# Moving attention work to other places in a stream of expert gathers: one pair of heads every 7 gathers instead of 8

**Trace summary.** How to read it: one execution, slowest core, us unless ns; L and a number is a source line. 1 busy time by engine, 2 the same in 40 slices (tenths; PEclk the granted TensorE clock), 3 DMA queues, 4 the chain that set the end, 5 groups by cost and what they waited for, 6 DMA issues and landing times.

```text
span 2273.6 us, 27112 instructions
## 1 busy us (share of the span) xinstructions
PE 1837.2 (81%) x9656; PEld 1202.7 (53%) x9656; DVE 1265.5 (56%) x2864; ACT 894.5 (39%) x2391; POOL 860.1 (38%) x679
## 2 busy tenths in 40 slices
PE   7898888867787769756877766789888779887998
PEld 6774666635454426412344422445554456667997
DVE  4632558867777765565566666655654600433542
ACT  3121344333444433345365645523223421654443
POOL 1300333355556344343344543444333300024654
PEclk9999988867688889887888977999989879898999
DMA  7121999989999999999999999999999954013553
GB/s 259 53 66 37 367 386 417 412 347 411 397 354 420 418 417 417 417 416 413 396 418 418 418 419 415 419 419 418 418 419 415 377 168 134 12 47 139 186 185 111
DMA packets 114583, 726.17 MB, mean 319 GB/s; under 512 B 12945, under 2 KB 12945, under 8 KB 43153
## 3 DMA queue, kind: packets, MB, share of 16 engines
q0 software_dynamic: 73728, 536.90, 57.7%
q1 hardware_dynamic: 40720, 187.54, 21.8%
HBM read 720.20 MB, written 2.10 MB: 318 GB/s over the span
## 4 chain that ended last, share of the span: by engine, by line
PE 50%; DMA 23%; DVE 9%; ACT 7%; issue 6%; POOL 6%; SPq 0%; DVEq 0%; POOLq 0%; ACTq 0%; PEldq 0%
PE ps L895 49%; DMA arena<-in_experts,arena_u 19%; POOL arena L2047 4%; DVE arena L2398 3%; DMA arena<-in_w_ada 2%; DMA gtrow<-in_w_ada 1%; ACT arena L1722 1%; ACT sel L1718 1%; ACT L1718 0%; POOL r_high L2074 0%; ACT arena L1744 0%; POOL arena L2030 0%; DVE selu L2135 0%; ACT upper L1900 0%; DMA middle<-in_w_late 0%
## 5 line engine op out<-in xcount | busy, mean ns | idle before, releaser
L895 PE MATMUL ps<-arena 128*128 128x256 f32 (+4 forms) x6088 | 1288.2, 510 | 274.0 <-ACT arena L1722 235.9
L895 PEld LDWEIGHTS ps<-arena 128*128 128x128 f32 (+2 forms) x6088 | 758.2, 175 | 746.0 <-issue 331.6
L2047 POOL DMA_INDIRECT arena<-in_experts,arena_u x512 | 600.5, 1173 | 882.4 <-PE ps L895 790.7
L2398 DVE CUSTOM_DVE_ANT_0 arena<-arena 128x1024 f32<-128x1024 f32 x512 | 644.4, 1264 | 442.3 <-DMA arena<-in_experts,arena_u 432.2
L1718 ACT ACTIVATE sel<-sel 128x1 f32<-128x1 f32 x512 | 102.5, 200 | 688.2 <-DVE sel L2398 671.9
L2074 POOL TENSOR_TENSOR r_low<-middle,r_low 128x1024 fp32r<-128x1024 f32 x48 | 122.2, 2550 | 258.6 <-ACT r_low L1876 258.6
L1722 ACT ACTIVATE arena<-arena,sel 128x32 f32<-128x32 f32 x512 | 164.5, 321 | 16.8
L895 PE MATMUL ps<-r_low 128*128 128x256 f32 (+1 forms) x1104 | 141.5, 291 | 11.6 <-POOL r_low L2074 5.9
L895 PEld LDWEIGHTS ps<-r_low 128*128 128x128 f32 x1104 | 138.0, 195 | 15.1 <-POOL r_low L2074 6.7
L895 PE MATMUL ps<-arena,consts 128*32 128x512 f32 (+5 forms) x656 | 86.2, 443 | 46.9 <-POOL arena L2030 32.9
L1711 ACT ACTIVATE arena<-consts,arena 128x32 f32<-128x32 f32 x512 | 120.7, 308 | 0.0
(11 more groups left out here) (244 smaller groups left out, 1539.2 us busy)
## 6 DMA issues: line engine op xcount, KB each, us to landing
arena<-in_w_front SPq DMA_DIRECT2D x88, 512.0 KB, 3.6
middle<-in_w_late SPq DMA_DIRECT2D x18, 2048.0 KB, 8.0
arena<-in_w_qkv SPq DMA_DIRECT2D x48, 512.0 KB, 4.7
arena<-in_w_late SPq DMA_DIRECT2D x22, 1024.0 KB, 13.2
gtrow<-in_w_ada SPq DMA_DIRECT2D x32, 512.0 KB
arena<-in_w_late SPq DMA_DIRECT2D x30, 512.0 KB
arena<-in_experts,arena_u POOLq DMA_INDIRECT x512
arena<-in_w_ada SPq DMA_DIRECT2D x16, 512.0 KB, 10.5
```

The source lines that it names most:

```text
L895: return nc.tensor.matmul(out_, lhsT, rhs, start=start, stop=stop_, skip_group_check=skip)
L2047: nc.gpsimd.indirect_dma_start(ring[n % RING], None, a["experts"], bass.IndirectOffsetOnAxis(ap=idxq[:, i % 4, k:k + 1], axis=0),).then_in ...
L2398: nc.vector.tensor_tensor_reduce(r[:, 0:D], r[:, 0:D], xrep[k % 4], 1.0, 0.0, ALU.mult, ALU.add, dots[:, n % 8:n % 8 + 1]).then_inc(s["dot ...
```

**Old kernel.**

| | us |
|---|---|
| median of 3 runs | 2272.31 |
| lowest, highest | 2264.19, 2275.43 |
| the profiled execution's own time | 2275.43 |
| its span in the profile | 2273.6 |

**Computes.**

```python
def block(xb):                       # PEER, for each block of 128 tokens
    ...
    u = expert_down[idx]             # idx: 128 tokens x 8 heads x 16 experts
    v = expert_up[idx]
    act = jax.nn.gelu(jnp.einsum("td,thkd->thk", xb, u), approximate=False)
    return jnp.einsum("thk,thkd->td", (gate * act), v)

def stick_breaking_mixer(h, w_qkv, w_o):   # second block
    ...
    for q0 in range(0, s, SB_BLOCK):       # 128 queries at a time, keys up to them
        z = jnp.einsum('bthd,bshd->bhts', q[:, q0:end], k[:, :end]) * scale
        mask = s_pos < t_pos
        sp = jnp.where(mask, jax.nn.softplus(z), 0.0)
        rest = lax.cumsum(sp, axis=3, reverse=True)
        a = jnp.exp(jnp.where(mask, z - rest, -jnp.inf))
        outs.append(jnp.einsum('bhts,bshd->bthd', a, v[:, :end]))
    ...
    return o @ w_o

def second_block(...):
    ...
    x = x + gt_m * rms_norm(stick_breaking_mixer(h, ...), norm_g[i, 1])
    ...
    x = x + gt_f * rms_norm(swiglu_ffn(h, ...), norm_g[i, 3])
```

**Modification.** Five numbers of the placement and four offsets in `half_plan` change. The values begin at gather 270 instead of 269 and come every 1.5 gathers instead of 1.25. The pairs of heads begin at 282 instead of 280 and come every 7 gathers instead of 8, so the last begins at 331 instead of 336. Inside a pair "sp" comes 7 gathers behind its start instead of 8, "rs" 8 instead of 10, "ex" 12 instead of 13, "av" 14 instead of 16 and "oc" 15 instead of 18. The output projection starts at 347 instead of 354, the branch at 364 instead of 369. The feed-forward network and the places of the norms stay. No instruction, transfer, buffer or wait is added or taken away.

```diff
-VALUES_AT, PAIRS_AT, PAIR_PACE = 269, 280, 8
+VALUES_AT, PAIRS_AT, PAIR_PACE = 270, 282, 7
 PAIR_END = PAIRS_AT + PAIR_PACE * (AHP - 1)
-OUT_AT = PAIR_END + 18
-MIX_AT = OUT_AT + 15
+OUT_AT = PAIR_END + 16
+MIX_AT = OUT_AT + 17
 FFN_AT, FFN_PACE = 387, 5
...
     for j in range(KD):
-        pe.append((VALUES_AT + 5 * j // 4, "v", j))
+        pe.append((VALUES_AT + 3 * j // 2, "v", j))
         if j % 4 == 3:
-            act.append((VALUES_AT + 5 * j // 4 + 2, "v", j // 4))
+            act.append((VALUES_AT + 3 * j // 2 + 2, "v", j // 4))
     for i in range(AHP):
         at = PAIRS_AT + PAIR_PACE * i
-        pe += [(at, "q", i), (at + 1, "k", i), (at + 4, "sc", i), (at + 10, "rs", i)]
+        pe += [(at, "q", i), (at + 1, "k", i), (at + 4, "sc", i), (at + 8, "rs", i)]
         act += [(at + 3, "qk", i), (at + 5, "ab", i)]
-        dve.append((at + 8, "sp", i))
+        dve.append((at + 7, "sp", i))
         act.append((at + PAIR_PACE + 5, "ex", i))
-        pe.append((at + PAIR_PACE + 8, "av", i))
-        act.append((at + PAIR_PACE + 10, "oc", i))
+        pe.append((at + PAIR_PACE + 7, "av", i))
+        act.append((at + PAIR_PACE + 8, "oc", i))
```

**Predicted.** The prediction took DMA to bound the kernel where the change acts, with room on TensorE. It summed 2272.3 - 1.5 (values' hole) + 0.4 (denser pair stage) = 2271 us, no measurable change, 8 times in 10 between 2259 and 2280 us.

**Outcome.** The kernel now needs 0.78% more time.

| | before | after |
|---|---|---|
| median, us | 2268.3 (6 runs) | 2287.28 (6 runs) |
| lowest, highest | 2264.19, 2275.43 | 2283.09, 2289.76 |
| profiled execution, span | 2273.6 | 2289.4 |

The ratio is 1.0078, with a 95% interval of 1.0058 to 1.0098: slower by about 18 us (19 by the medians). "Before" was timed again beside it, so its median differs a little from the 2272.31 us above.

The account below looks back on a forecast made before the run.

Parts of the forecast that it names:

- DMA bounds the stage, and its rate is all that counts: Pair stage and output projection: transfers run at 418 and 408 GB/s, share 1.00 or more; only holes can be won.
- TensorE has room, a denser pair stage may cost a few tenths: Pair stage: TensorE busy 14.41 of 20 us, output projection 4.97; a denser pair stage adds 0.4 us.
- The values' hole of 3.1 us may lose half: Values stage: 354 against 418 GB/s over 20 us; spreading over 1.5 gathers instead of 1.25 may save 1.5 us.
- All of the earlier finish turns into a pause before the feed-forward stage: Pairs, output projection and branch end 5 to 7 gathers (14 to 19 us) earlier; feed-forward still starts at gather 387.
- The way to slower that the prediction named: Pair stage: late row sums return ring slots late, 3.1 us hole in each of 8 pairs, 2297 us; any slower outcome 0.06.

**Why the prediction was wrong.**

**The main cause.** The kernel became 18 us slower (2287.28 against 2268.3 us) because the work of a pair of heads, which goes in a loop over TensorE, ScalarE and VectorE, no longer fitted beside its gathers. The period of 7 gathers puts every second pair of heads on an odd gather, and the tighter places inside a pair (the row sums 8 gathers behind its start instead of 10, VectorE's part of the softplus 7 instead of 8) take the slack that could have borne part of that. TensorE sums gathers in twos, behind the odd ones; with an odd start the scores come behind one more pair of sums, and the sum of the gather that ScalarE weighs last before its softplus has to wait until that softplus is over. The ring of 8 buffers gets its places back later (the waits of the gathers' issues for TensorE grew from 109.8 to 127.5 us from 1120 to 1345 us), and DMA, which had moved 419 GB/s over the 180 us of the pair stage, fell to 360, 25 us of transfers. The number that shows it: with pairs as dense on average as in the changed kernel (8 and 6 gathers in turn) and all starts even the kernel took 2264.73 us, 0.9998 of before; the same kernel shifted by one gather, so that all starts were odd, took 2282.88 us, 1.0074 of before. That odd starts cost this much in tight places is shown; that they do it by the two ways named is read from the timelines.

**"DMA bounds the stage, and its rate is all that counts": right.** The last dot product of the gather stream moved by 18.0 us and the span by 15.8 us, and over the kernel before and nine variants the time followed the DMA rate of the stage in the main.

**"TensorE has room, a denser pair stage may cost a few tenths": this is the step that failed.** The term was 0.4 us; it measured 25 us of lost transfers. The room was read from shares of busy time, 14 of 20 us for TensorE, and from a chain of waits made of gathers. But TensorE's idle time was not free time. It lay inside a loop: k, ScalarE's copy, the scores, the softplus on ScalarE, VectorE's part, row sums, the next k. Every engine works it off in program order between the gathers' own work, and each idles while the next has its turn. That this loop was the thing at its limit in the changed kernel is shown by taking work out of it: with half of the matmuls of q and k left out the changed kernel took 2267.53 us, 1.0013 of before, so that 15 of the 18 us came back, though in the changed kernel TensorE was busy for only 126 of the 180 us. Its pairs start on the same gathers as those of the changed kernel, so the odd starts cost this much only where the loop has no room.

The trace of the kernel before held two hints. TensorE waited 51.3 us for ScalarE's weights from 1120 to 1345 us, in 13 waits of up to 5.9 us, the long ones behind a block of exponential and softplus:

```profile
PE ps L895 <- ACT arena L1722: 51.3, 13, 5.9
```

And its chain of waits wasn't made of gathers alone. From 1173 to 1213 us it ran through the loop, TensorE, the end of ScalarE's softplus, TensorE again (start us, us, what):

```profile
1173.31 17.05 PE ps L895 x88
1190.38 0.82 ACT arena L1767
1191.23 0.85 ACT arena L1769
1192.13 0.83 issue
1192.96 1.28 ACT L1772
1195.31 17.44 PE ps L895 x104
```

The prediction read only the pieces of gathers behind these. DMA still moved 419 GB/s in this stage: the ring of 8 buffers covered the waits.

**"The values' hole of 3.1 us may lose half": right in kind, more than forecast.** The stretch of 60 us around the values went from 396 to 414 GB/s, worth 2.6 us.

**"All of the earlier finish turns into a pause before the feed-forward stage": only in counts of gathers.** A pair took 23.0 us at 7 gathers, against 22.2 us at 8 before, so that in time nothing finished earlier.

**The way to slower that the prediction named was close in size, and too narrow in its cause.** It said that row sums behind a softplus with one gather of slack would open a hole of 3.1 us in each of 8 pairs, 2297 us; all outcomes slower by over 0.5% together had 6%. The loss was 25 / 8 = 3.2 us a pair on average, but that is partly luck: the first two pairs ran at the pace of before (2.88 and 2.84 us a gather against 2.86), the sixth at 4.01. The slack of these places is only one part: with the row sums alone put back, two gathers later, the kernel still took 2278.22 us (1.0051 of before), with 8 gathers from an even start the same tight places took 2264.56 us, no slower than before, and with the places of before the period of 7 still took 2276.22 us (1.0031 of before, 1.0006 to 1.0056). What the prediction didn't count was where the starts fall: with a period of 8 and the tight places, the shift of all pairs from gather 280 to 281 alone raised the ratio from 0.9988 to 1.0052.

**What stays open.** An odd start does at least three things, and no run parts them: a pair of sums ahead of the scores, a buffer held through ScalarE's block, and a wait of TensorE for GpSimd, which spreads the indices and weights of the next head of 16 gathers. This wait was 12.1 us in 5 waits with 8 gathers from an odd start and nothing from an even one, 8.9 against 4.3 us with 8 and 6 gathers in turn, and 5.2 us in the changed kernel against 2.3 before. So the odd start is shown as a cause, and how much of it goes by the sums in twos isn't. Nor does the number of odd starts give the size: four of them in the changed kernel cost as much as eight with 8 and 6 gathers in turn, where in every second pair the next pair's k also stands ahead of the row sums. How much of the 11 us of the tight places (2287.28 - 2276.22) belongs to which place is open too: putting the row sums back gave about 6 us and VectorE's part about 2, both with intervals that overlap that of the changed kernel. The granted clock isn't the cause: it was 0.84 in the stage before and 0.82 after, and 0.79 in the kernel with half of q and k, which took 2267.53 us.

The Trainium skill, page "PSUM — Partial Sum Buffer", section "Engine vs sequencer instructions", calls the queues of ScalarE, VectorE and GpSimd strict FIFO and says that matmuls start in program order. The trace agrees for VectorE: while it waited 12.9 us for the softplus, no dot product started, and the one behind it followed 0.87 us after the wait ended.

**What to carry to other kernels.**

Before work beside a stream is set on a new period, list what in the stream has a period of its own (here sums in twos, heads of 16, a ring of 8) and see which residues the new period reaches; 8 to 7 is not only denser, it changes the parity of every second place. A busy share well under 1 doesn't say that an engine has room: follow one item around all engines in the timeline, and take the longest block in the loop against what the ring of buffers can bridge. If a period has to shrink, try steps that keep the residues (8 and 6 in turn) before giving it up.

**What the runs showed of the hardware that was not expected.**

A switch of ScalarE's tables took 1.28 us and no more in the timelines above: the activation ahead of one load ends at 1215.39 us, the load runs from 1215.41 us, and the exponential behind it starts at 1216.71 us. The Trainium skill, page "ScalarE: Activation LUTs", section "What ACT_TABLE_LOAD costs", gives about 1283 ns for the load, which agrees, and about 1380 ns for a drain with it, 2.66 us in all; the drain doesn't show here, and the measurement decides.

With one core running, gathers of rows of 8 KB with the weights' transfers between them held 417 to 419 GB/s for eight slices of 57.2 us in a row in the kernel after (from 1316 us on), and 419 GB/s over 1160 to 1340 us in the kernel before.
